# Splitting a 31-tap depthwise convolution between VectorE and a ScalarE/GpSimd pair

### Which function is being tuned?

```python
y_attn = _mla_attention(q_nope, q_rope, k_nope, k_rope, v)   # softmax(q k) v, 8 heads
a, gt = jnp.split(p[..., o3:], 2, axis=-1)                   # p = rmsnorm(x) @ w_in
u = a * jax.nn.sigmoid(gt)
u = _dwconv(u, w_dw_conv[l], b_dw_conv[l])                   # 31 taps, each channel by itself
u = jax.nn.silu(_layernorm(u, g_conv_ln[l], b_conv_ln[l]))
y = jnp.concatenate([y_attn, u], axis=-1) @ w_o[l]
x = x + y
```

### What does the change do?

The taps 0 to 13 of each tile stay on VectorE, in its two accumulators. For taps 14 to 30 ScalarE writes the product of the shifted input and the tap's weight into one of three buffers, and GpSimd adds the products into an accumulator of its own; then it adds VectorE's odd accumulator, and the sum to the even one. The two joining additions of GpSimd stand in place of VectorE's one. 14 products are made ahead of the attention, and the rest behind each block by `products_by`; `taps_by` follows it in proportion. Waits are added where buffers are shared.

```diff
--- before.py
+++ after.py
@@ -54,9 +54,11 @@
 ND = 64
 MLA_SCALE = (ND + RD) ** -0.5
 CONV_K = 31
+POOL_TAPS = 17
+DVE_TAPS = CONV_K - POOL_TAPS
 HALO = CONV_K // 2
 PV_BLOCKS = ((0, 1), (2, 3))
-FIRST_TAPS = 14
+FIRST_PRODUCTS = 14
 BLOCKS = PAIRS * 2 * TT
 FF2 = 2816
 F2T = FF2 // P
@@ -257,7 +259,9 @@
         krf = arena[:, 5, :]
         vt_f = arena[:, 5, :]
         rot = arena[:, 6:8, :]
-
+        prod = arena[:, 29:32, :]
+
+        conv_pools = (sq[:, 3, :], ssum[:, :], ssum[:, :], ssum[:, :])
         un = arena[:, 0:4, :]
         lat_hi, lat_lo = split[:, 0:5, :], split[:, 5:10, :]
         vvs = (arena[:, 4, :], arena[:, 7, :])
@@ -404,6 +408,9 @@
         pv_done = late_sem("pv_done")
         o2_out = late_sem("o2_out")
         tap_done = late_sem("tap_done")
+        prod_ready = late_sem("prod_ready")
+        prod_used = late_sem("prod_used")
+        conv_sum = late_sem("conv_sum")
         k_done = late_sem("k_done")
         vt_out = late_sem("vt_out")
         v_turned = late_sem("v_turned")
@@ -423,9 +430,13 @@
 
         block = ctx.enter_context(nc.Block())
 
+        def products_by(g):
+
+            return min(HT * POOL_TAPS, FIRST_PRODUCTS + -(-(HT * POOL_TAPS - FIRST_PRODUCTS) * (g + 1) // (BLOCKS - 4)))
+
         def taps_by(g):
 
-            return min(HT * CONV_K, FIRST_TAPS + -(-(HT * CONV_K - FIRST_TAPS) * (g + 1) // (BLOCKS - 2)))
+            return min(HT * DVE_TAPS, -(-(products_by(g) + 2) * DVE_TAPS // POOL_TAPS))
 
         def meet(eng, number, beside=None):
 
@@ -673,6 +684,26 @@
             with pool.Fori(0, DEPTH2) as l:
                 add_squares(KT, 0, 0, 0)
 
+                for i in range(HT):
+                    for r in range(1, POOL_TAPS):
+                        pool.wait_ge(prod_ready, i * POOL_TAPS + r + 1)
+                        if i > 0 and r == 1:
+
+                            pool.wait_ge(conv_ready, i)
+
+                            pool.wait_ge(stat_ready, 3)
+                        if r > 1:
+
+                            pool.wait_ge(prod_used, i * (POOL_TAPS - 1) + r - 1)
+                        nc.gpsimd.tensor_tensor(conv_pools[i], prod[:, i * POOL_TAPS % 3, :] if r == 1 else conv_pools[i],
+                                                prod[:, (i * POOL_TAPS + r) % 3, :], ALU.add).then_inc(prod_used, 1)
+
+                    pool.wait_ge(tap_done, (i + 1) * DVE_TAPS)
+                    pool.wait_ge(prod_used, (i + 1) * (POOL_TAPS - 1))
+                    nc.gpsimd.tensor_tensor(conv_pools[i], conv_pools[i], conv_odd[i % 2], ALU.add).then_inc(conv_sum, 1)
+                    pool.wait_ge(conv_sum, i + 1)
+                    nc.gpsimd.tensor_tensor(conv[:, i, :], conv[:, i, :], conv_pools[i], ALU.add).then_inc(conv_ready, 1)
+
                 add_squares(KT, KT + KVT + QT + HT, KT + KVT + QT + HT - 4, 4)
                 meet(pool, l + 1)
 
@@ -937,19 +968,42 @@
                     act.wait_ge(proj_out, 4 + j + 1)
                     nc.scalar.activation(gf[:, j, :], gf[:, j, :], ACT.Sigmoid).then_inc(glu_sig, 1)
                 nc.scalar.preload_act_table_set(LN_EXP)
+                prods = 0
+
+                def products(count):
+
+                    nonlocal prods
+                    for n in range(prods, min(prods + count, HT * POOL_TAPS)):
+                        i, r = n // POOL_TAPS, n % POOL_TAPS
+                        if r == 0:
+                            act.wait_ge(u_ready, i + 1)
+                            act.wait_ge(pad_zero, 2)
+                        if n >= 3:
+
+                            i3, r3 = (n - 3) // POOL_TAPS, (n - 3) % POOL_TAPS
+                            act.wait_ge(prod_used, i3 * (POOL_TAPS - 1) + max(r3, 1))
+                        nc.scalar.activation(prod[:, n % 3, :], upad[:, i, DVE_TAPS + r:DVE_TAPS + r + S], ACT.Copy,
+                                             scale=cols2[:, L_TAP + i * 32 + DVE_TAPS + r:L_TAP + i * 32 + DVE_TAPS + r + 1]
+                                             ).then_inc(prod_ready, 1)
+                        prods += 1
+
                 for k in range(KT):
                     split2(M_Q + SLOTS + k)
+                    if k >= 4:
+                        products(1)
                 for t in range(QT):
                     act.wait_ge(proj_out, 8 + t + 1)
                     square(cq_f[:, t, :], t, KT, KT - 1)
                 for k in range(4):
                     split2(M_KV + SLOTS + k)
+                    products(1)
                 rsqrt_guess(2)
                 for t in range(QT):
                     act.wait_ge(cn_ready, t + 1)
                     nc.scalar.activation(lat_hi[:, t, :], cq_f[:, t, :], ACT.Copy).then_inc(lat_round, 1)
                 for k in range(QT):
                     split2(M_PAIR + k)
+                    products(1)
                 for t in range(KVT):
                     act.wait_ge(proj_out, 8 + QT + t + 1)
                     square(ckv_f[:, t, :], t, KT + QT, KT + QT - 2)
@@ -983,6 +1037,7 @@
                     nc.scalar.activation(vvs[i % 2], bank, ACT.Copy).then_inc(vv_ready, 1)
 
                 stage_q(0)
+                products(3)
                 for hd in range(2):
                     stage_k(0, hd, first_banks[1][hd])
                 stage_v(0, first_banks[2])
@@ -1009,6 +1064,9 @@
                         b = (g - 2) % TT
                         act.wait_ge(pt_made, g - 1)
                         head = (g - 2) // TT
+                        if b == 0 and head == 1:
+
+                            act.wait_ge(conv_ready, 1)
                         if b == 0 and head >= 2:
 
                             act.wait_ge(pv_done, head - 1)
@@ -1034,7 +1092,9 @@
                         t = m - 3
                         act.wait_ge(o2_out, 2 * t + 2)
                         nc.scalar.activation(h_hi[:, O_TILES[t], :], o2_f[:, t, :], ACT.Copy).then_inc(o_round, 1)
+                    products(products_by(g) - prods)
                 out_of(PAIRS - 1, 1)
+                products(HT * POOL_TAPS)
 
                 act.wait_ge(o2_out, 2 * PAIRS)
                 nc.scalar.activation(h_hi[:, O_TILES[3], :], o2_f[:, 3, :], ACT.Copy).then_inc(o_round, 1)
@@ -1482,8 +1542,8 @@
 
 
                     nonlocal tap
-                    for n in range(tap, min(tap + count, HT * CONV_K)):
-                        i, m = n // CONV_K, n % CONV_K
+                    for n in range(tap, min(tap + count, HT * DVE_TAPS)):
+                        i, m = n // DVE_TAPS, n % DVE_TAPS
                         acc = conv_odd[i % 2] if m % 2 else conv[:, i, :]
                         src = upad[:, i, m:m + S]
                         w = cols2[:, L_TAP + i * 32 + m:L_TAP + i * 32 + m + 1]
@@ -1491,17 +1551,16 @@
                             dve.wait_ge(u_ready, i + 1)
                             ins = nc.vector.tensor_scalar(acc, src, w, cols2[:, L_BDW + i:L_BDW + i + 1], ALU.mult, ALU.add)
                         elif m == 1:
+                            if i >= 2:
+
+                                dve.wait_ge(conv_ready, i - 1)
                             ins = nc.vector.tensor_scalar(acc, src, w, None, ALU.mult)
                         else:
 
-                            dve.wait_ge(tap_done, i * CONV_K + m - 1)
+                            dve.wait_ge(tap_done, i * DVE_TAPS + m - 1)
                             ins = stt(acc, src, w, acc, ALU.mult, ALU.add)
                         ins.then_inc(tap_done, 1)
                         tap += 1
-                        if m == CONV_K - 1:
-
-                            dve.wait_ge(tap_done, i * CONV_K + CONV_K)
-                            tt(conv[:, i, :], conv[:, i, :], conv_odd[i % 2], ALU.add).then_inc(conv_ready, 1)
 
                 for k in range(4, KT):
                     split2_lo(M_Q + SLOTS + k)
@@ -1621,7 +1680,7 @@
                         t = m - 4
                         dve.wait_ge(o_round, t + 1)
                         rest(h_lo[:, O_TILES[t], :], o2_f[:, t, :], h_hi[:, O_TILES[t], :]).then_inc(o_split, 1)
-                taps(HT * CONV_K)
+                taps(HT * DVE_TAPS)
                 dve.wait_ge(o_round, HT)
                 rest(h_lo[:, O_TILES[3], :], o2_f[:, 3, :], h_hi[:, O_TILES[3], :]).then_inc(o_split, 1)
```

### What does the profiler show before the change?

The page is one execution under the profiler, slowest core; times in us unless marked ns, Lnnn a source line. Parts: engine busy times, 40 slices in busy tenths (PEclk is TensorE's granted clock), DMA queues, the critical chain, the costliest instruction groups (busy, mean ns, idle before and its releaser), DMA issues.

```text
span 2197.7 us, 26792 instructions
## 1 busy us (share of the span) xinstructions
PE 1966.1 (89%) x8323; PEld 1561.5 (71%) x8323; DVE 1273.8 (58%) x2096; ACT 928.1 (42%) x1671; POOL 92.3 (4%) x80
## 2 busy tenths in 40 slices
PE   7999989889999969777899999996958699999997
PEld 6777768668878847544578887785736477888786
DVE  4443346543333354999656666434699857575634
ACT  4555464343433334444444434333444454343432
POOL 0001100110000011000010000001000001000000
PEclk8999989999999989899999999998988899999998
DMA  3122112123322213200033333222211022333222
GB/s 123 47 67 67 61 35 96 58 83 99 96 89 97 95 44 83 54 22 29 23 93 96 95 100 92 91 80 79 70 27 34 10 77 82 102 90 104 87 99 78
DMA packets 148124, 162.35 MB, mean 74 GB/s; under 512 B 34104, under 2 KB 102670, under 8 KB 148044
## 3 DMA queue, kind: packets, MB, share of 16 engines
q1 hardware_dynamic: 148044, 161.38, 24.3%
HBM read 159.24 MB, written 2.10 MB: 73 GB/s over the span
## 4 chain that ended last, share of the span: by engine, by line
PE 76%; DVE 18%; ACT 3%; issue 2%; DVEq 0%; POOL 0%; DMA 0%; SPq 0%; ACTq 0%; POOLq 0%
PE bank_a L1748 13%; PE bank_a L1749 13%; PE bank_a L1750 13%; PE bank_b L1748 11%; PE bank_b L1750 11%; PE bank_b L1749 11%; DVE arena L1139 7%; DVE arena L1136 2%; DVE soft L1600 2%; DVE h_lo L1139 1%; DVE w_lo L1136 1%; DVE arena L1608 1%; PE bank_a L1835 1%; PE bank_b L2074 1%; DVE h_lo L1136 1%
## 5 line engine op out<-in xcount | busy, mean ns | idle before, releaser
L1136 DVE TENSOR_TENSOR w_lo<-w_raw,w_hi 128x512 fp32r<-128x512 f32 (+3 forms) x617 | 419.2, 688 | 714.8 <-ACT w_hi L917 394.0
L917 ACT ACTIVATE w_hi<-w_raw 128x512 fp32r<-128x512 f32 (+3 forms) x392 | 232.2, 603 | 487.9 <-PE bank_a L1750 270.5
L1748 PE MATMUL bank_a<-h_hi,w_hi 128*128 128x512 f32 x848 | 338.9, 400 | 65.5 <-DVE w_lo L1136 43.1
L1749 PE MATMUL bank_a<-h_lo,w_hi 128*128 128x512 f32 x848 | 335.3, 395 | 0.0
L1750 PE MATMUL bank_a<-h_hi,w_lo 128*128 128x512 f32 x848 | 334.8, 395 | 0.0
L1748 PE MATMUL bank_b<-h_hi,w_hi 128*128 128x512 f32 x816 | 321.8, 394 | 9.4 <-DVE var L1154 6.8
L1749 PE MATMUL bank_b<-h_lo,w_hi 128*128 128x512 f32 x816 | 318.8, 391 | 0.0
L1750 PE MATMUL bank_b<-h_hi,w_lo 128*128 128x512 f32 x816 | 318.8, 391 | 0.0
L1139 DVE SCALAR_TENSOR_TENSOR arena<-arena,cols 128x512 f32<-128x512 f32 (+2 forms) x440 | 290.5, 716 | 14.4 <-ACT arena L767 14.4
L689 ACT ACTIVATE w_hi<-w_raw 128x512 fp32r<-128x512 f32 x225 | 140.4, 631 | 326.8 <-PE bank_a L1750 178.6
L1748 PEld LDWEIGHTS bank_a<-h_hi,w_hi 128*128 128x128 f32 x848 | 162.8, 192 | 106.5 <-DVE w_lo L1136 46.8
(11 more groups left out here) (226 smaller groups left out, 2344.2 us busy)
## 6 DMA issues: line engine op xcount, KB each, us to landing
w_raw<-in_w_up_dram SPq DMA_DIRECT2D x240, 256.0 KB, 3.1
w_raw<-in_w_down_dram SPq DMA_DIRECT2D x152, 256.0 KB, 2.6
w_raw<-in_w_in_dram SPq DMA_DIRECT2D x64, 256.0 KB, 3.0
w_raw<-in_w_gate_dram SPq DMA_DIRECT2D x32, 256.0 KB, 3.0
w_raw<-in_w_o_dram SPq DMA_DIRECT2D x32, 256.0 KB, 2.6
w_raw<-in_w_out_dram SPq DMA_DIRECT2D x16, 256.0 KB, 2.6
w_raw<-in_w_in_dram SPq DMA_DIRECT2D x16, 192.0 KB, 2.4
w_raw<-in_w_in_dram SPq DMA_DIRECT2D x16, 144.0 KB, 2.1
```

The costliest lines, as they stand in the source:

```text
L917: nc.scalar.activation(w_hi[:, s, 0:c], w_raw[:, s, 0:c], ACT.Copy).then_inc(w_round, 1)
L1136: return nc.vector.tensor_tensor(out_, a, b, op)
L1748: nc.tensor.matmul(out_, a_hi, b_hi, start=start, stop=False, skip_group_check=loose)
L1749: nc.tensor.matmul(out_, a_hi, b_lo, start=False, stop=False, skip_group_check=loose)
```

### How fast was the old version?

| | |
|---|---|
| median of 3 runs | 2199.11 us (2198.84 to 2199.45) |
| profiled execution, its own time | 2199.45 us |
| its span in the profile | 2197.7 us |
| mean granted TensorE clock | 0.948 of full speed |
| TensorE matmul busy | 1966.1 us, 89% |
| VectorE (DVE) busy | 1273.8 us, 58% |
| ScalarE (ACT) busy | 928.1 us, 42% |
| GpSimd (POOL) busy | 92.3 us, 4% |
| chain that ended last | PE 76%, DVE 18%, ACT 3% |

### Did it help?

The edit cost 0.53% of the run time.

| | before | after |
|---|---|---|
| median | 2198.98 us (4 runs, 2198.79 to 2199.45) | 2209.46 us (4 runs, 2207.36 to 2212.45; three more on record, 2210.58 to 2214.04) |
| ratio to before | | 1.0053, 95% interval 1.0039 to 1.0067 |

The kernel became slower by 10.5 us. The forecast was 20 us faster. First the page of the kernel after: busy time by engine, and the chain that ended last.

What follows compares the result with a forecast made beforehand. VectorE was taken to bound each layer's attention. Per layer 49 us saved less 29 us contention left 20, halved to 10 by other losses, 20 us in all: 2179 us, range 2150 to 2217.

Steps and rivals of the forecast that it cites:

- VectorE set the attention's pace: In each layer's attention VectorE is the limit, working 125.24 of 130 us; work taken off shortens it until TensorE is reached.
- the removed work was worth about 49 us: Per layer, 68 tap instructions and four joining additions leave VectorE, 0.69 us each, 49 us.
- ScalarE and GpSimd have room for their part: Per layer ScalarE's 68 products add 41 us to 59.35; GpSimd's 72 additions, 121 us, just fit if begun before the attention.
- the price falls on instructions that work in SBUF: Beside GpSimd's additions, VectorE's two-SBUF-operand operation took 1488 ns instead of 0.69 us; one with a PSUM operand stayed at 677.
- The rival that the prediction named: Every addition meets a two-operand VectorE operation: 58 us paid for 49, 9 us per layer, about 2217 us; chance of slower 0.30.
- the price of contention: Per layer, GpSimd's 72 additions would cost VectorE 58 us if all met a two-operand operation; half was counted, 29 us.
- The share: Half the additions cost nothing, as about half of VectorE's time left per block is row maximum, reciprocal and PSUM work.
- The 0.80: Cost in us of one GpSimd addition to a two-operand VectorE operation, from 1488 ns measured against 0.69 us.
- the early additions: GpSimd's additions begin before the attention so that 121 us fit; no separate cost was given for them there.
- The halving of what was left: Of 20 us left per layer, ScalarE's stalls, products ahead of the attention and TensorE's floor eat half, 10 us.
- TensorE's 95 us floor: In each layer's attention TensorE works 95.44 us at a granted clock of 0.87, limiting how far the stretch can shorten.
- ScalarE's stalls: ScalarE waits behind GpSimd's three product buffers; one of three losses that together eat 10 us per layer.

### Why was the prediction wrong?

The prediction said: VectorE sets the pace of the attention; the change takes 72 instructions worth 49 us per layer off it; GpSimd's 72 additions hold VectorE back by 0.80 us for each that meets one of its instructions on two SBUF operands, but only about half meet one, 29 us; half of the rest is lost elsewhere; so 20 us faster in all. It was 10.5 us slower.

**The main cause.** An addition of GpSimd on 128x512 float32 in SBUF costs VectorE as much time as the tap that it replaces (about 0.69 us against 0.65), so the trade in the attention is nearly even, and 13 of the additions were made where the change takes nothing off VectorE. With the additions cut to 8 columns and all else as in the change, the kernel took 2136.66 us instead of 2209.46: 72.8 us, seven times the loss. With 72 such additions per layer put beside the kernel before, on tiles without use, and TensorE waiting for the last of them, it took 2303.82 instead of 2198.30: 0.73 us for each.

**What held.** That VectorE set the attention's pace: with the taps taken off and the additions cut to 8 columns, the attention fell from 134 to 100 us in the first layer and to 103 in the second. That the removed work was worth about 49 us: 129.92 us of VectorE's time before, 83.00 with the additions cut, 46.9 us. That ScalarE and GpSimd have room for their part: in the first layer's attention they were busy 93.38 and 82.32 of 132 us, though ScalarE's products took 0.72 us each and not 0.6. That the price falls on instructions that work in SBUF, while those that read PSUM go free: the row maximum took 684 ns before and 679 after. The rival that the prediction named, every addition meeting an instruction at 0.80 us and 9 us per layer lost, had the right sign; the loss was 5 per layer, and it came from fewer meetings at a higher price each.

**The step that failed: the price of contention, half of the 72 additions at 0.80 us, 29 us.** In the first layer's attention the 59 additions cost 123.87 - 83.00 = 40.9 us of VectorE's time, where the 46.9 had been saved. Of the 6 us left the stretch fell by 3 only: for the other 3 VectorE stood idle ahead of its splits of weights, waiting for the rounded part from ScalarE (2.4 and 0.6 us, nothing before the change). Ahead of it 13 more cost 8.3 us. That is 49.2 us in this layer for 72, against 29 counted. Both factors were too small. Against the same instructions with the additions cut, 50 of VectorE's in the first layer are longer by over 0.3 us, by 0.96 us on average: 41 in the attention, 9 ahead of it. That is 50 for 72 additions, not 36, at 0.96 us, not 0.80. The share was reckoned with only two-input instructions as victims. But the product with the reciprocal, one input in SBUF, went from 487 to 687 ns, and the taps of one input from 482 to 1510 (three in each kernel). And a held instruction mostly costs more than 0.80: for a split of weights it is 1.75 - 0.68 = 1.07 us. The 0.80 came from the mean of eight instructions behind the attention (1488 ns), the first of which took 0.75 us ahead of GpSimd's first addition, so it was not the price of a meeting; and it was taken against a tap's share of busy time, 0.69 us, where a tap's mean duration was 746 ns.

The Trainium skill says in its "GPSIMD Engine Reference", section 1, Specifications, that GpSimd's SBUF interfaces are shared with VectorE, with contention where VectorE runs in a mode on two ports or has two SBUF inputs. The trace agrees for two inputs in SBUF (the split, 0.68 to 1.75 us), and the row maximum, whose input lies in PSUM, is not held. The one-input instructions that are held, the tap to 1510 ns, are the fast ones, 482 to 487 ns for 512 columns where those of two inputs take some 0.69 us; that fits a mode on two ports, but no run here shows the mode.

**A second step, not seen: the early additions.** The prediction spread one price and one gain over the layer; ahead of the attention it counted ScalarE's products as a cost, but not GpSimd's additions. But ahead of the attention VectorE keeps its 14 taps; only additions are new. They lie beside the splits of weights and of keys on the chain that the attention starts from. Kernel before, in order of time (start us, us):

```profile
917.76 2.62 DVE L1136 TENSOR_TENSOR h_lo<-arena,h_hi 64x512 fp32r<-64x512 f32 x4
920.29 3.40 DVE L1139 SCALAR_TENSOR_TENSOR arena<-arena,cols 128x512 f32<-128x512 f32 x5
```

Kernel after, VectorE and GpSimd:

```profile
921.67 5.76 DVE L1196 TENSOR_TENSOR h_lo<-arena,h_hi 64x512 fp32r<-64x512 f32 x4
921.80 5.09 POOL L698 TENSOR_TENSOR sq<-sq,arena 128x512 f32<-128x512 f32 x3 [12.95 <-ACT arena L985]
```

While the three additions run, the four splits take 3.1 us longer, 1.05 for each addition. With the 13 early additions cut to 8 columns, the products still made, the kernel took 2191.43 us: the whole loss, and 7 us more, came from them. They are not a mistake that could just be moved: spread over the attention instead they left the kernel at 2208.66.

**A step with the wrong engine.** The halving of what was left was put down to TensorE's 95 us floor and ScalarE's stalls. With the additions cut the attention took 100 us, with ScalarE busy 93.11 of 101 and TensorE 86.38 at a granted clock of 0.98. So TensorE's 95 us were no floor, as they had been read at a clock of 0.87, and there was room for 34 us in the first layer and 31 in the second. With the additions whole, 3 of them were left. ScalarE did not stall behind the three product buffers either: 0.1 us of idle time ahead of 54 products.

### To carry to other kernels

Work moved from VectorE to GpSimd on tiles in SBUF was paid for on VectorE here. Before such a move, compare VectorE's duration of the instruction removed (0.65 us here, joining additions among them) with what each addition of GpSimd adds to VectorE (0.69 to 0.77 us), not with GpSimd's idle time. Read the price from single instructions that met an addition, count one-input fast instructions among the victims, and leave out those that read PSUM. Moved work costs also where nothing was removed: ahead of the attention it was 8.3 us per layer. Placing it beside stretches in which VectorE idles or works from PSUM would follow from this; no run here tried it.

### What did the runs show of the hardware?

- An addition of GpSimd that touches no data of VectorE's lengthened VectorE's instructions on SBUF: beside additions of scratch tiles the taps took 1005 ns on average instead of 746. In the changed kernel additions of 128x512 float32 held a split by 1.07 us (0.68 to 1.75) and the one-input taps by 1.03 (482 to 1510 ns), and in the attention one cost 0.69 us of VectorE's time on average. At 8 columns (220 to 582 ns on GpSimd by group) no lengthening was left: taps at 746 ns, as before.
- GpSimd's additions were longer beside more work of VectorE on SBUF: beside the full set of taps one took 1642 ns on average, with fewer of them 1377.
- TensorE's mean granted clock in the first layer's attention was lower where the stretch was longer for the same matmuls and TensorE stood idle for more of it: 0.76 with the additions put beside the kernel before (180 us), 0.87 before and after the change (135 and 132 us), 0.98 with the additions cut (101 us). Its busy time there was 108.65, 98.89, 98.70 and 86.38 us.
